# Three tiles for an expert pair, and a moved modulation block, in a two-layer mixture-of-experts trunk

**Trace summary.** The page is one execution under the profiler, slowest core; times in us unless marked ns, Lnnn a source line. Parts: engine busy times, 40 slices in busy tenths (PEclk is TensorE's granted clock), DMA queues, the critical chain, the costliest instruction groups (busy, mean ns, idle before and its releaser), DMA issues.

```text
span 846.2 us, 7222 instructions
## 1 busy us (share of the span) xinstructions
PE 673.1 (80%) x2952; PEld 268.2 (32%) x2953; DVE 191.2 (23%) x502; ACT 102.3 (12%) x203; POOL 18.9 (2%) x26
## 2 busy tenths in 40 slices
PE   4499997988466279999998899444199999979995
PEld 0144453422001024333333333232134333323331
DVE  0547035256301001101010000746301011001002
ACT  0110133111001011010001000221101010101001
POOL 0000000000000000000000000000100000000000
PEclk9689999999667569999999999575599999999998
DMA  8898457999989649999999999961169999999981
GB/s 346 321 374 344 139 185 302 393 357 425 422 323 344 272 134 429 426 426 428 428 424 428 431 424 418 425 261 50 53 251 429 428 426 428 424 429 428 428 351 50
DMA packets 39248, 292.04 MB, mean 345 GB/s; under 512 B 4484, under 2 KB 6276, under 8 KB 20772
## 3 DMA queue, kind: packets, MB, share of 16 engines
q1 hardware_dynamic: 32132, 272.03, 77.8%
q0 software_dynamic: 3040, 11.01, 3.4%
q10 hardware_dynamic: 4032, 8.39, 2.9%
HBM read 287.75 MB, written 3.67 MB: 344 GB/s over the span
## 4 chain that ended last, share of the span: by engine, by line
PE 34%; DMA 23%; DVE 6%; issue 1%; ACT 1%; PEldq 0%; PEld 0%; ACTq 0%; DVEq 0%; POOLq 0%
PE bank L596 25%; DMA ring<-in_w_up_dram 14%; DMA ring<-in_w_gate_dram 7%; PE bank L616 4%; PE bank L589 1%; DMA work<-h_rows,slot_row 1%; DVE x L1132 1%; DVE work L1126 1%; PE bank L858 1%; PE bank L868 1%; ACT work L883 1%; DVE h L1114 1%; DVE h L1100 0%; PEldq L432 0%; PE bank L611 0%
## 5 line engine op out<-in xcount | busy, mean ns | idle before, releaser
L596 PE MATMUL bank<-ring,work 128*64 128x512 f32 x1536 | 344.0, 605 | 26.3 <-DMA ring<-in_w_up_dram 18.4
L596 PEld LDWEIGHTS bank<-ring,work 128*64 128x64 f32 x1536 | 118.4, 139 | 247.9 <-issue 245.5
L751 PE MATMUL bank<-ring,hT 128*128 128x512 f32 x160 | 72.1, 613 | 0.8 <-ACT hT L913 0.8
L483 PE MATMUL bank<-ring,condT 128*32 128x512 f32 x384 | 56.0, 715 | 18.2 <-DMA ring<-in_w_ada_dram 17.9
L1282 DVE TENSOR_TENSOR work<-work,bank 128x512 f32<-128x512 f32 x16 | 11.0, 687 | 239.9 <-PE bank L596 239.9
L616 PE MATMUL bank<-hT,work 128*128 128x512 f32 x128 | 60.2, 595 | 1.8 <-DVE hT L1286 1.8
L883 ACT ACTIVATE work<-bank 128x512 f32<-128x512 f32 x51 | 30.0, 597 | 233.6 <-PE bank L589 138.3
L1286 DVE COPY hT<-bank 128x512 f32<-128x512 f32 x16 | 11.1, 692 | 159.3 <-PE bank L596 159.3
L751 PEld LDWEIGHTS bank<-ring,hT 128*128 128x128 f32 x160 | 31.3, 197 | 40.5 <-issue 40.5
L498 PE MATMUL bank<-modp,sel_b 32*128 32x512 bf16 x48 | 11.5, 493 | 28.9 <-DVE work L1126 13.0
L616 PEld LDWEIGHTS bank<-hT,work 128*128 128x128 f32 x128 | 22.2, 192 | 21.4 <-issue 21.4
(11 more groups left out here) (208 smaller groups left out, 402.9 us busy)
## 6 DMA issues: line engine op xcount, KB each, us to landing
ring<-in_w_gate_dram SPq DMA_DIRECT2D x32, 2048.0 KB, 29.3
ring<-in_w_up_dram SPq DMA_DIRECT2D x32, 2048.0 KB, 29.1
ring<-in_w_down_dram SPq DMA_DIRECT2D x32, 2048.0 KB, 30.4
ring<-in_w_ada_dram SPq DMA_DIRECT2D x24, 2048.0 KB, 16.7
ring<-in_w_in_dram SPq DMA_DIRECT2D x5, 2048.0 KB, 20.1
ring<-in_w_out_dram SPq DMA_DIRECT2D x2, 2048.0 KB, 10.1
h_rows<-h POOLq DMA_DIRECT2D x4, 512.0 KB, 5.7
gam<-in_norm_g_dram ACTq DMA_DIRECT2D x3, 512.0 KB, 5.0
```

The costliest lines, as they stand in the source:

```text
L483: mm(bank[ADA_BANK[b]][32 * g:32 * g + 32, :], condT[:, k, :], w[:, g, :], start=k == 0, stop=False, skip_group_check=True)
L596: last = mm(out[CAP * q:CAP * (q + 1), :], lhs[:, k, CAP * q:CAP * (q + 1)], w(k), start=k == 0, stop=k == nk - 1, skip_group_check=True)
L751: last = mm(bank[i % 2][:, :], hT[:, k, s * P:(s + 1) * P], w[:, k, :], start=k == 0, stop=k == KD - 1)
```

**Timings so far.**

| what | value |
|---|---|
| median of 3 executions | 850.48 us (848.09 to 850.51) |
| the profiled execution's own time | 848.03 us |
| its span, first to last instruction | 846.2 us |
| TensorE matmul busy | 673.1 us (80%) |
| VectorE, ScalarE busy | 191.2 us, 102.3 us |
| DMA | 292.04 MB, mean 345 GB/s |
| granted TensorE clock, mean | 0.893 |
| share of the chain that ended last | PE 34%, DMA 23%, DVE 6% |
| weights fetched for the overflow, on ScalarE's queue | 24 transfers of 256 KB |

**Reference program.**

```python
def moe(h, router_w, router_b, w_gate, w_up, w_down):
    scores = sigmoid(h @ router_w)                     # 256 x 16
    sel = scores + router_b
    # the best of four groups of four experts, then the two best experts in it
    ...
    wts = wts / wts.sum(-1)
    g = einsum('td,edf->tef', t, w_gate)               # 1024 -> 512
    u = einsum('td,edf->tef', t, w_up)
    a = silu(g) * u * gates[:, :, None]
    return einsum('tef,efd->td', a, w_down)            # 512 -> 1024

for l in range(2):
    mod = silu(cond) @ w_ada[l] + b_ada[l]             # 6 vectors: sh1, sc1, g1, sh2, sc2, g2
    h = rms_norm(x, norm1_g[l]) * (1 + sc1) + sh1
    x = x + g1 * mixer(h)                              # layer 0: attention and gating, layer 1: pooling
    h = rms_norm(x, norm2_g[l]) * (1 + sc2) + sh2
    x = x + g2 * moe(h, ...)
```

**Modification.** Pair p now holds experts p and p+8. The routing gives the first 64 slots, or 96 where it has more than 64 tokens, and the second what is left of 128. The products run in three tiles of 32, 32 and 64 columns; the first takes either expert's weights, by a register that TensorE reads for each pair. The overflow takes what doesn't fit in the room. Block 5 is loaded behind layer 0's experts and multiplied in the norm after layer 0, in another bank. The layer's first gather waits for its index alone; the second waits until the overflow part is past. The slot tables of pairs 1 to 7 come after the branch on the count.

```diff
-ADA_BANK = (6, 7, 6, 0, 7, 7)
+ADA_BANK = (6, 7, 6, 0, 7, 4)
...
-    first += [("ada", 12 + i, i_slot) for i, i_slot in enumerate((4, 5, 6, 1, 3, 7, 8, 0, 2, 1, 4, 5))]
-    second = [("pool", 0, 0)]
+    first += [("ada", 12 + i, i_slot) for i, i_slot in enumerate((4, 5, 6, 1, 3, 7, 8, 0))]
+    second = [("ada", 20 + i, (7 + i) % NSLOT) for i in range(4)] + [("pool", 0, 2)]
...
-                    eng.dma_start(slot(i), expert_weights(w, l, 2 * p + j % 2, k)).then_inc(w_landed[i], 16)
+                    eng.dma_start(slot(i), expert_weights(w, l, p + NPAIR * (j % 2), k)).then_inc(w_landed[i], 16)
...
-                eng.wait_ge(ovf_pe, 3 * OVF_PE * (NE + 1) * (l + 1) + 1)
                 for p in range(NPAIR):
                     eng.wait_ge(rows_ready, 2 * l + 1 + (p > 0))
+                    if p == 1:
+                        eng.wait_ge(ovf_pe, tile_count(OVF_PE, l + 1, 0, 0))
...
-            with eng.If(n1 > CAP):
+            with eng.If(n1 > 0):
+                before()
...
+            def three_tiles(out, lhs, slots, of, width, nk, first=0):
+                a, b = (SLOT * i for i in slots)
+                tiles = ((ring[:, bass.ds(of * (b - a) + a, SLOT)], 0, 32), (ring[:, b:b + SLOT], 32, 64),
+                         (ring[:, a:a + SLOT], 64, 128))
+                for k in range(nk):
+                    for w, c0, c1 in tiles:
+                        last = mm(out[c0:c1, :], lhs[:, k, c0:c1], w[:, width * k + first:width * k + first + 512],
+                                  start=k == 0, stop=k == nk - 1, skip_group_check=True)
+                return last
...
+                if p == 0:
+                    eng.wait_ge(routed, l + 1)
+                of = eng.value_load(of_b[0:1, p:p + 1], min_val=0, max_val=1)
                 wait_unit(0, 1)
-                project(bank[4], xg, slots[0:2]).then_inc(gate_done, 1)
+                project(bank[4], slots[0:2], of).then_inc(gate_done, 1)
...
             residual_gates(1, 0, G2)
+            eng.wait_ge(gate_sb, 7)
+            ada_products(5, range(5))
             eng.wait_ge(res_used, 8)
-            norm_modulation(2)
+            for s in range(NS):
+                norm_scales(2, s)
+                norm_shifts(2, s)
+                if s == 0:
+                    ada_products(5, range(5, KD))
+                    ada_bias(5)
...
-                chain(eng.scalar_tensor_tensor(w16, pp, 1.0, mask, ALU.add, ALU.mult))
-                chain(eng.tensor_scalar(posm[:, :, 0:NE], w16, 1.0, None, ALU.subtract))
-                one_hot(0, 2).then_inc(S_ready, 1)
+                counts = bank[6][:, 96:112]
+                room = rt[:, 64:80]
+                lost, slot_of = r2(224), r2(192)
+                chain(eng.tensor_scalar(rt[:, 80:88], counts[:, 0:NPAIR], CAP + 0.5, 32.0, ALU.is_gt, ALU.mult))
+                chain(eng.tensor_scalar(rt[:, 64:72], rt[:, 80:88], float(CAP), None, ALU.add))
+                chain(eng.tensor_scalar(rt[:, 72:80], rt[:, 64:72], -1.0, float(P), ALU.mult, ALU.add))
+                chain(eng.scalar_tensor_tensor(w16, pp, LOST, mask, ALU.add, ALU.mult))
+                chain(eng.tensor_scalar(posm[:, :, 0:NE], w16, LOST, None, ALU.subtract))
+                room_b = room.unsqueeze(1).broadcast_to([P, NS, NE])
+                chain(eng.tensor_tensor(lost, posm[:, :, 0:NE], room_b, ALU.is_ge))
+                chain(eng.scalar_tensor_tensor(slot_of, lost, LOST, posm[:, :, 0:NE], ALU.mult, ALU.add))
+                one_hot(0, 0, 1)
+                one_hot(1, 0, 1).then_inc(S_ready, 1)
+                chain(eng.tensor_tensor(posm[:, :, 0:NE], posm[:, :, 0:NE], room_b, ALU.subtract))
...
+                eng.tensor_scalar(of_b[:, :], counts[0:1, 0:NPAIR], CAP + 0.5, None, ALU.is_lt)
```

More of the change, by code:

```diff
@@ L61 @@
 C_TOK = C_PART + NPART - 1
-C_HALF = C_TOK + NS
-C_N = C_HALF + 8
+C_AT = C_TOK + NS
+C_N = C_AT + P + CAP
 def constant_table():
@@ L86, in constant_table @@
     t[:, C_TOK:C_TOK + NS] = i[:, None] + P * np.arange(NS)
-    half = (i[:, None] // CAP == np.arange(2)).astype(np.float32)
-    t[:, C_HALF:C_HALF + 8] = (half[:, :, None] * (np.arange(4) < 3)).reshape(P, 8)
+    t[:, C_AT:C_AT + P] = (i + CAP) % P
+    t[:, C_AT + P:C_AT + P + CAP] = (np.arange(CAP) + CAP // 2) % CAP
     inv = np.float32(10000.0) ** (-np.arange(16, dtype=np.float32) / 16)
@@ L103 @@
 OVF_PE, OVF_DVE = KD + KF + 4, 6
+OVF_TILES = 4
+LOST = 1000.0
 def ring_plan():
@@ L116, in ring_plan @@
              ("ada", 11, 0)]
-    first += [("ada", 12 + i, i_slot) for i, i_slot in enumerate((4, 5, 6, 1, 3, 7, 8, 0, 2, 1, 4, 5))]
-    second = [("pool", 0, 0)]
+    first += [("ada", 12 + i, i_slot) for i, i_slot in enumerate((4, 5, 6, 1, 3, 7, 8, 0))]
+    second = [("ada", 20 + i, (7 + i) % NSLOT) for i in range(4)] + [("pool", 0, 2)]
     units, layers = {}, []
-    for plan, start in ((first, 6), (second, 1)):
+    for plan, start in ((first, 4), (second, 3)):
         for kind, u, slot in plan:
@@ L171, in trunk_kernel @@
         cnt = sb("cnt", [1, NE + 3], I32)
+        of_b = sb("of_b", [1, NPAIR], I32)
         vecs = sb("vecs", [P, 2 * 64 + P + 4 + 4])
@@ L216, in trunk_kernel @@
         STg = [work[:, a:a + 256].rearrange("p (s t) -> p s t", s=NS) for a in (3072, 3328)]
-        S = hTf[:, 0:1024].bitcast(BF16).rearrange("p (s c) -> p s c", s=NS)
+        S = (hTf[:, 0:1024].bitcast(BF16).rearrange("p (s q c) -> p s q c", s=NS, q=NPAIR),
+             hTf[:, 1024:1536].bitcast(BF16).rearrange("p (s q c) -> p s q c", s=NS, q=NPAIR))
         gate = work[:, 1024:2048].rearrange("p (q n) -> p q n", q=2)
@@ L227, in trunk_kernel @@
         o_w = [(gam[:, 0:512], gam[:, 512:1024]), (work[:, 1024:1536], work[:, 1536:2048]),
-               (work[:, 512:1024], hTf[:, 1536:2048])]
+               (work[:, 3328:3840], hTf[:, 1536:2048])]
         o_y = work[:, 2048:2560]
@@ L285, in trunk_kernel, with tile_count @@
         pool_v = pool_w[0].rearrange("g (j p) n -> p (g j) n", p=P)
+        def tile_count(per_tile, l, u, q, start=1):
+            return OVF_TILES * per_tile * u + (OVF_TILES * per_tile * (NE + 1) * l + per_tile * q + start)
         @block.sync
@@ L404, in _, with overflow @@
                                            ).then_inc(xs_in[p % 2], 16)
-        def overflow(eng, own, per_tile, l, tile, alone, landed=()):
+        def overflow(eng, own, per_tile, l, tile, landed=(), before=lambda: None):
             def skip(tiles):
@@ L416, in tiles_of @@
             def tiles_of(u, e, n):
[L417 to L420, removed]
+                tile(u, e, 0)
+                with eng.If(n > CAP):
+                    for q in range(1, OVF_TILES):
+                        tile(u, e, q)
                     eng.nop()
@@ L427, in tiles_of @@
                         eng.nop()
-                    skip(2)
+                    skip(OVF_TILES - 1)
                 eng.nop()
             n1 = eng.value_load(cnt[0:1, NE:NE + 1], min_val=0, max_val=NS * P)
-            with eng.If(n1 > CAP):
+            with eng.If(n1 > 0):
+                before()
                 e1 = eng.value_load(cnt[0:1, NE + 1:NE + 2], min_val=0, max_val=NE - 1)
@@ L435, in overflow @@
                 n2 = eng.value_load(cnt[0:1, NE + 2:NE + 3], min_val=0, max_val=NS * P)
-                with eng.If(n2 > CAP):
+                with eng.If(n2 > 0):
                     with eng.Fori(0, NE) as e:
                         ne = eng.value_load(cnt[0:1, bass.ds(e, 1)], min_val=0, max_val=NS * P)
-                        with eng.If(ne > CAP):
+                        with eng.If(ne > 0):
                             tiles_of(e + 1, e, ne)
@@ L446, in overflow @@
                                 eng.nop()
-                            skip(3)
+                            skip(OVF_TILES)
                         eng.nop()
@@ L452, in overflow @@
                         eng.wait_ge(ovf_pe, tile_count(OVF_PE, l, 1, 0))
-                    skip(3 * NE)
+                    skip(OVF_TILES * NE)
                 eng.nop()
             with eng.Else():
-                alone(l)
-                skip(3 * (NE + 1))
+                before()
+                skip(OVF_TILES * (NE + 1))
                 eng.nop()
-        def tile_count(per_tile, l, u, q, start=1):
-            return 3 * per_tile * u + (3 * per_tile * (NE + 1) * l + per_tile * q + start)
         def mod_unit(j, hf):
@@ L473, in ada_products @@
             def ada_products(b, chunks=range(KD)):
-                if 0 in chunks and b in (2, 5):
-                    eng.wait_ge(mod_ready, (1, 5)[b == 5])
+                if 0 in chunks and b == 2:
+                    eng.wait_ge(mod_ready, 1)
                 for k in chunks:
@@ L572, in route, with slot_tables @@
                     ada_products(4, range(5, 7))
-                for part, pairs in enumerate((range(1), range(1, NPAIR))):
-                    eng.wait_ge(S_ready, 2 * l + part + 1)
-                    for p in pairs:
```

(121 more changed lines are left out.)

**Estimate beforehand.** Expert layers were taken as bound by the weight stream at 427 GB/s. Gains of 31.4, 14.7 and 19.6 us sum to 65.7, less 5 for fewer free slots; net 60 us, predicting 790 us, range 775 to 818.

**Outcome.** The kernel now needs 38.4% more time.

The changed kernel takes 1176.57 us (median of 4; 1171.8 to 1179.02) against 849.61 us before: 1.3844 times as long, 95% interval 1.3793 to 1.3895.

A forecast was written before the change was run, and what follows sets the result against it.

The forecast's parts named there:

- the third tile should cost little: Products of each expert pair: a third tile adds little, as two tiles take 1.08 us and four take 1.07 us.
- The way to the other side: Expert pairs: register-addressed tiles don't overlap or stall TensorE's queue; a pair takes 36 us, time near 900 us; slower 0.09.
- The sum of the gains: Mainly layer 0: stream time and moved bytes give back 65.7 us, less 5 us for fewer free slots; net 60 us.
- the overflow tile and its 6.3 MB go: Layer 0: with 96 slots for a large expert, no overflow; its 6.3 MB vanish, 14.7 us at 427 GB/s.
- the stream stands still less: Layer 0, 240 to 318 us: the stream gives 255 instead of 427 GB/s; the 31.4 us lost return.
- block 5's 8.4 MB move behind layer 0: Modulation block 5's weights, 19.6 us, move behind layer 0's experts into a stretch that moves only 147 GB/s.
- the 102 us put down to a wait for TensorE's queue: Before layer 0's first gather at 295.32 us: the last 102 us of its wait are for TensorE's queue.
- The register hides: Each expert pair: a register read of 1 to 2 us hides behind about 29.5 us of weights.
- block 5 delay the norm behind layer 0 by 3 us: Behind layer 0: block 5, now placed there, delays the next norm by about 3 us.
- the earlier gather win 3 us back: Layer 1: the first gather no longer waits for the overflow branch; 3 us back, after a longer vector chain.

**Why the prediction was wrong.**

**The main cause.** TensorE doesn't run the tile of 64 columns beside the tiles of 32. A pair's products are 24 steps, and each step multiplies all of the pair's tiles once. A step takes 0.98 us for the two tiles of 32 and then 1.01 us for the 64, 1.99 us in all, where two tiles of 64 took 0.86 us. That makes 47.64 us of a pair's products instead of 20.75 us, and pairs 52.63 us apart instead of 25.75 us, well over the 29.5 us in which a pair's weights come (six units of 2.1 MB at 427 GB/s); all 16 pairs become bound by TensorE, and the kernel takes 1176.57 us instead of 849.61 us. With the tile of 64 cut in two of 32 and nothing else altered, it took 787.76 us; with tiles of 32, 32 and 64 in the old kernel and nothing else of the change, that took 1246.8 us instead of 851.01 us.

The Trainium skill, "TensorEngine Tiling (Array Packing)", section "Key Properties", says that "Changing tiling mode (not just tile) drains the TensorE", and that "Different tiles can execute LdWeights and Matmul in parallel". The traces agree with both: tiles of the same width load together every 0.43 us, while another width loads only 0.96 to 1.01 us after the last load before it. That it is a drain which holds the other width back is the page's account; no run here tells it from another reason.

**The step that failed: "the third tile should cost little".** It put the third tile at nothing, a pair's products at the old 20.75 us and pairs at the old 25.75 us; they measured 47.64 us and 52.63 us. It was argued from two neighbouring rows of the old overflow tile: two tiles of 64 side by side took 1.08 us and four of 32 took 1.07 us. Both are true, and both are of equal tiles; a mixed set was in neither. What the case needed was in the same rows, in the start times and not the durations: the group of 64s began at 250.29 us and the 32s at 251.30 us. Behind one another, in different banks, the two widths didn't overlap, and the 1.01 us from one to the other is more than the 0.86 us that a step takes in a run of equal tiles. Read as a change of width, those rows give 1.0 + 1.0 us for a step and 48 us for 24 steps, beside the 47.64 us measured.

**The way to the other side was named, with another reason and too small.** It had the register-addressed tiles fail to overlap or stall TensorE's queue, a pair of 36 us and a time near 900 us; slower had a chance of 0.09. TensorE did become the bound of all 16 pairs, but not by the register (with a fixed address in its place the kernel stayed at 1174.29 us, one run). And 36 us is about what three tiles at half a step each would make (24 x 3 x 0.43 us and 5 us between pairs, 36 us); a tile that runs alone takes a whole step, and there are two groups with a change between them: 52.63 us.

**The sum of the gains held, but only where TensorE isn't the bound.** The forecast was that the overflow tile and its 6.3 MB go, that the stream stands still less, that block 5's 8.4 MB move behind layer 0, and that 60 us come back: 790 us. With four equal tiles the kernel took 787.76 us, and its trace has the gain where it was forecast: layer 0's last scatter (the products that add a pair's rows to the layer's sum) ends at 466.56 us instead of 528.47 us, 61.9 us earlier, the stream holds 426 GB/s from 236 to 450 us, and 286.00 MB are moved instead of 292.04 MB. The parts fit too: up to the last unit that layer 0 waits for (505.5 us before, 443.5 us with four equal tiles) the queues moved 355 and 372 GB/s on average, so some 14 MB less; that is about 34 us at 427 GB/s (forecast 34.3 us) and leaves 28 us for the stream's standing still (forecast 26.4 us). In the changed kernel itself the first pair starts at 235.90 us instead of 303.91 us, but what that wins is spent at once, since each pair loses 26.9 us. One reading was off without touching the sum: the 102 us put down to a wait for TensorE's queue are GpSimd's whole idle time before the first gather. Its index was written at 208.42 us, so 87 us of them were that wait.

**The register hides.** The forecast gave its read 1 to 2 us a pair, behind the wait for weights. With four equal tiles pairs follow in 25.74 us against 25.75 us before. Only at a layer's first pair do 1.5 us of issue stand between the evacuation of the gathered rows and the first product, where it was 0.19 us; the read stands at that place in the program, though no run took it out.

**Layer 1: both small terms were off, and what it won was lost again.** The forecast had block 5 delay the norm behind layer 0 by 3 us and the earlier gather win 3 us back, nothing in sum. With four equal tiles the stretch from layer 0's last scatter to layer 1's first product is 80.6 us against 84.3 us, and the rest of the program 237.2 us against 233.5 us: 3.6 us won, 3.7 us lost. Block 5 delayed nothing: the pooling products on the norm's last rows start 19.0 us behind the scatter, before 19.2 us. These products then won 1.7 us that were in no term, 2.05 us at a granted clock of 1.00 (2.4 GHz) instead of 3.78 us at 0.50 (1.2 GHz). Chains of the kernel before and of the one with four equal tiles, the scatter and then the pooling products:

```profile
524.78 3.69 PE bank L616 x8
...
547.70 3.78 PE bank L858 x16
```

```profile
462.87 3.69 PE bank L636 x8
...
485.52 2.05 PE bank L883 x16
```

Ahead of the faster ones TensorE had multiplied block 5; but in the changed kernel it had done so too, and there they took 3.78 us at 0.50, so what decides the clock there stays open. The gather, which now starts 0.92 us after its index instead of 9.18 us, won only 1.6 us (from the last transposes ahead of the routing to the first product, 30.7 us against 32.3 us). What won't let the first pair start sooner is no longer the gather but the slot tables (the small products that give each slot its token), which now come after the branch: 2.46 us of issue and 2.49 us of small matmuls on TensorE (chain of the changed kernel):

```profile
733.59 2.46 issue
736.04 2.49 PE bank L591 x28
738.53 1.92 PE bank L600 x8
```

Most of the 3.7 us lost behind it is the clock: with four equal tiles the products after the two long weight waits of layer 1 (33.56 and 30.88 us) took 8.77 us each at a mean granted clock of 0.81, between its two levels; before, after waits of 27.48 and 31.90 us, they took 7.09 us at 1.00. What lowered it was not tested.

**What to carry to other kernels.**

Column tiles of 32 and 64 in float32 were free company here only for tiles of their own width: cut everything that is to run side by side into equal tiles, even where that makes more instructions (144 matmuls of mixed width took 47.64 us, 192 of equal width 20.74 us). If widths must be mixed, finish all steps of one width before the other, which here gave back 5.4 of the 26.9 us that a pair lost (one run, 1090.48 us). And when rows are compared to price a new shape, look at when the next one starts, not at how long each one lasts.

**What the runs showed of the hardware that was not expected.**

A tile of 64 columns by itself takes the time of two of them side by side (0.43 us a pass, and two passes make a step), so what doesn't run beside something costs a full step. A change of width adds some 0.1 us to a group of two passes (0.98 and 1.01 us against 0.86 us); in a stretch of one width the next step's passes follow every 0.43 us without a gap. A matmul whose weights come by a register runs beside one with a fixed address and costs nothing that the pairs' spacing shows (25.74 us with four equal tiles and the register, 25.75 us in the kernel before).

The small bf16 matmuls of the slot tables may pay the same price: 28 with alternating widths of 128 and 64 took 2.49 us, where 14 of one width had taken 0.54 us before, both at a granted clock of 0.50 (1.2 GHz). This wasn't taken apart, and both widths accumulate into the same columns, so the cause stays open.
